# MLP blocks 1 to 3: input transposed on VectorE and placed by transfers on two queues

**Trace summary.** One profiled execution on the slowest core, in us unless ns is written; L12 is line 12 of the kernel. 1 busy time (PEld: TensorE's weight loads), 2 busy tenths in 40 slices (PEclk: granted clock), 3 DMA queues, 4 the chain that ended last, 5 costly groups with the idle time before them and its releaser, 6 DMA issues.

```text
span 984.3 us, 14878 instructions; the slowest of 8 cores (982.5 to 984.3 us)
## 1 busy us (share of the span) xinstructions
PE 965.0 (98%) x5342; PEld 496.6 (50%) x5342; DVE 404.4 (41%) x665; ACT 343.7 (35%) x612; POOL 34.8 (4%) x50
## 2 busy tenths in 40 slices
PE   5999999999999999999999999999999999999997
PEld 3555666776554544444444444444444444444443
DVE  3464233334558123565555542334323442334222
ACT  3564323112212851564544342233312341233211
POOL 3000000000000000010101000000000000000000
PEclk9999999999999999999999999999999999999999
DMA  9999304656669018759798992310142012310021
GB/s 198 223 210 174 66 1 57 107 91 102 113 102 195 2 26 130 141 104 221 141 203 166 187 182 65 108 43 1 44 129 77 10 43 65 89 62 1 1 86 65
DMA packets 52378, 99.14 MB, mean 101 GB/s; under 512 B 6705, under 2 KB 32561, under 8 KB 52306
## 3 DMA queue, kind: packets, MB, share of 16 engines
q0 software_dynamic: 32608, 46.45, 33.1%
q1 hardware_dynamic: 19696, 51.73, 16.8%
q10 hardware_dynamic: 2, 0.00, 0.0%
HBM read 127.78 MB, written 16.84 MB: 147 GB/s over the span
## 4 chain that ended last, share of the span: by engine, by line
PE 97%; DMA 2%; DVE 0%; issue 0%; ACT 0%; POOL 0%; DVEq 0%; ACTq 0%; POOLq 0%
PE ps L323 94%; PE ps L326 3%; DMA arena<-w_in 2%; DVE arena L356 0%; ACT arena L336 0%; POOL arena L359 0%; DVE arena L346 0%; ACT junkb L336 0%; DVEq L173 0%; DVE tmpA L339 0%; DVE sm L350 0%; DVEq L140 0%; ACTq L140 0%; DVE sm L339 0%; POOLq L152 0%
## 5 line engine op out<-in xcount | busy, mean ns | idle before, releaser
L323 PE MATMUL ps<-arena 128*128 128x512 bf16 (+2 forms) x4528 | 916.9, 364 | 5.7 <-DVE arena L356 2.9
L323 PEld LDWEIGHTS ps<-arena 128*128 128x128 bf16 x4528 | 449.2, 103 | 455.4 <-issue 7.2
L336 ACT ACTIVATE tmpA<-ps 128x512 f32<-128x512 f32 x226 | 133.6, 595 | 323.2 <-PE ps L323 308.6
L339 DVE TENSOR_TENSOR arena<-tmpA 128x512 bf16<-128x512 f32 x128 | 88.1, 691 | 112.4 <-ACT tmpA L336 112.3
L339 DVE TENSOR_TENSOR arena<-ps,tmpA 128x512 bf16<-128x512 f32 x64 | 43.8, 690 | 147.0 <-ACT tmpA L336 127.8
L336 ACT ACTIVATE junkb<-ps 128x512 bf16<-128x512 f32 x64 | 38.2, 597 | 162.5 <-DVE tmpA L339 105.8
L336 ACT ACTIVATE arena<-ps 128x512 bf16<-128x512 f32 (+2 forms) x74 | 49.5, 680 | 68.4 <-PE ps L323 34.1
L339 DVE TENSOR_TENSOR tmpA<-ps,gbt 128x512 f32<-128x512 f32 x64 | 44.1, 689 | 27.9 <-PE ps L323 27.6
L336 ACT ACTIVATE junkb<-arena 128x1024 bf16<-128x1024 f32 (+1 forms) x33 | 34.7, 1051 | 58.0 <-DMA arena<-out 48.8
L339 DVE TENSOR_TENSOR sm<-sm 128x1 f32<-128x1 f32 x32 | 5.1, 159 | 112.0 <-ACT junkb L336 112.0
L336 ACT ACT_TABLE_LOAD x35 | 44.9, 1283 | 11.3 <-DVE mv L656 3.1
(11 more groups left out here) (42 smaller groups left out, 183.3 us busy)
## 6 DMA issues: line engine op xcount, KB each, us to landing
arena<-xh SPq DMA_DIRECT2D x32, 512.0 KB, 9.3
arena<-w_ff POOLq DMA_DIRECT2D x16, 1024.0 KB, 25.6
out<-arena SPq DMA_DIRECT2D x31, 512.0 KB, 3.9
arena<-out SPq DMA_DIRECT2D x28, 512.0 KB, 5.0
arena<-convw POOLq DMA_DIRECT2D x16, 768.0 KB, 8.4
arena<-w_in POOLq DMA_DIRECT2D x4, 1024.0 KB, 66.7
arena<-w_in POOLq DMA_DIRECT2D x2, 2048.0 KB, 25.5
arena<-w_in POOLq DMA_DIRECT2D x4, 512.0 KB, 20.2
```

What stands on the lines that cost most here:

```text
L323: kb.op("pe", lambda e: e.matmul(out_ap, lhsT=lhsT, rhs=rhs, start=start, stop=stop, skip_group_check=skip), reads=reads, writes=writes)
L336: kb.op("act", lambda e: e.activation(out=out_ap, in_=in_ap, func=func, **kw), reads=reads, writes=writes)
L339: kb.op(eng, lambda e: e.tensor_tensor(out=out_ap, in0=in0, in1=in1, op=op), reads=reads, writes=writes)
```

**Starting point.**

- time, median of 3 runs: 986.33 us
- profiled execution: its own time: 985.9 us
- its span (slowest core): 984.3 us
- spans of the 8 cores: 982.5 to 984.3 us
- granted TensorE clock, mean of a core: 0.997 to 1.0
- busy: PE / DVE / ACT / POOL: 98% / 41% / 35% / 4%

**Reference program.**

```python
def rms_norm(x, g):
    xf = x.astype(jnp.float32)
    y = xf * lax.rsqrt(jnp.mean(xf * xf, axis=-1, keepdims=True) + RMS_EPS)
    return (y * g.astype(jnp.float32)).astype(x.dtype)

def reference(x, ...):
    ...
    h = h + rms_norm(merged @ w_o, mix_post_g)      # x: (4, 4096, 1024)
    v = rms_norm(h, mlp_pre_g)
    v = jnp.square(jax.nn.relu(v @ w_ff1)) @ w_ff2  # w_ff1 1024 x 4096, w_ff2 4096 x 1024
    h = h + rms_norm(v, mlp_post_g)
    return h
```

**Patch.** For blocks 1 to 3 the 8 transposing matmuls of each of the 12 tiles and the copies from PSUM go. A tile is now made of 32 tokens from each of the four 128-token groups of the block, loaded by four transfers of 32 rows. After the norm, one VectorE instruction transposes the 32 x 32 squares of the 128 x 1024 tile into another buffer of `xb`, and 16 transfers from SBUF to SBUF (32 partitions of 512 bytes each), by turns issued from SyncE and ScalarE, carry the pieces to `hT`. This is done at the first four half tiles of FF2 (before: at one of the two half tiles of each of the four tiles). `hT` is laid out anew for all blocks: 16 groups of 32 tokens, with the 8 slices of the model dimension inside a group, so a matmul of FF1 reads 16 runs of 32 elements, 256 elements apart, where it read one run of 512. Block 0 keeps the transposes on TensorE and writes the new layout.

```diff
--- before.py
+++ after.py
@@ -211,7 +211,7 @@
         wgc = aview(OFF_C, 8192, k=8, n=1024)
         XT_OFF = [OFF_C + 8192, OFF_C + 10240, OFF_S + 4096, OFF_S + 6144]
         xt = [aview(o, 2048).bitcast(F32) for o in XT_OFF]
-        hT = aview(OFF_S, 4096, k=8, t=512)
+        hT = aview(OFF_S, 4096, s=16, k=8, t=32)
         pwf = arena[:, OFF_Z:OFF_Z + Z_N].bitcast(F32).rearrange("p (k t) -> p k t", k=8)[:, :, 0:256]
         pws = xb[:, 0:2, :].rearrange("p b (k n) -> p (b k) n", k=4)
 
@@ -257,8 +257,14 @@
         kb.reg("wgc", (OFF_C, 8192))
         for b in range(4):
             kb.reg(("xt", b), (XT_OFF[b], 2048))
-            kb.reg(("hT", b), (OFF_S, 4096))
-        kb.disjoint([("hT", b) for b in range(4)])
+            kb.reg(("hTp", b), (OFF_S, 4096))
+            kb.reg(("xq", b), (XT_OFF[0], 2048))
+        HT = [("hT", x, q, c) for x in range(4) for q in range(4) for c in range(4)]
+        for k in HT:
+            kb.reg(k, (OFF_S, 4096))
+        kb.disjoint(HT)
+        kb.disjoint([("hTp", b) for b in range(4)])
+        kb.disjoint([("xq", b) for b in range(4)])
         for h in range(2):
             kb.reg(("xth", h), (XT_OFF[1] + h * 1024, 1024))
         kb.disjoint([("utm", h, r) for h in range(2) for r in range(16)])
@@ -379,6 +385,11 @@
             st["k"] = (k + 1) % 16
             return k
 
+        def next_xb():
+            bi = st["xi"]
+            st["xi"] = (bi + 1) % 3
+            return bi
+
         def rstd_col(P, k):
             ACT(sm[:P, 16 + k:17 + k], sm[:P, k:k + 1], AF.Sqrt, [("sm", k), "eps0"], [("sm", 16 + k)],
                 bias=epst[:P, 0:1], scale=1.0 / DM)
@@ -386,12 +397,12 @@
             return sm[:P, 32 + k:33 + k], ("sm", 32 + k)
 
         def norm_part(P, src_ap, src_key, gslot):
+            src_keys = src_key if isinstance(src_key, list) else [src_key]
             k = next_k()
-            bi = st["xi"]
-            st["xi"] = (bi + 1) % 3
-            ACT(junk[:P, :], src_ap, AF.Square, [src_key], ["junkb", ("sm", k)], accum=sm[:P, k:k + 1])
+            bi = next_xb()
+            ACT(junk[:P, :], src_ap, AF.Square, src_keys, ["junkb", ("sm", k)], accum=sm[:P, k:k + 1])
             rs, rsk = rstd_col(P, k)
-            STT(xb[:P, bi, :], src_ap, rs, gb[:P, gslot, :], ALU.mult, ALU.mult, [src_key, rsk, ("gb", gslot)], [("xb", bi)])
+            STT(xb[:P, bi, :], src_ap, rs, gb[:P, gslot, :], ALU.mult, ALU.mult, src_keys + [rsk, ("gb", gslot)], [("xb", bi)])
             return bi
 
         def transp_part(P, bi, evict):
@@ -826,9 +837,8 @@
             DMA("sp", xt[j % 4], xmain[j], [], [("xt", j % 4)])
 
         def h_transp(j, bi):
-            tl = j % 4
             transp_part(128, bi, lambda b, psb: COPY(
-                alt(), hT[:, :, tl * 128:(tl + 1) * 128], psb.rearrange("p (k t) -> p k t", k=8), [PSK(b)], [("hT", tl)]))
+                alt(), hT[:, 4 * j:4 * j + 4, :, :], psb.rearrange("p (k s t) -> p s k t", k=8, s=4), [PSK(b)], [("hTp", j)]))
 
         e_pend = []
 
@@ -865,24 +875,39 @@
         ff2_load(1, 2)
 
 
-        def s6_norm(j):
-            DMA("sp", xt[0], omain[j], [("outh", j)], [("xt", 0)])
-            return norm_part(128, xt[0], ("xt", 0), 0)
-
-        def ff1_unit(fc):
+        def s6_load(blk, x):
+            for q in range(4):
+                DMA("sp", xt[0][32 * q:32 * q + 32, :], omain[4 * blk + q][32 * x:32 * x + 32, :], [("outh", 4 * blk + q)], [("xq", q)])
+
+        def s6_norm():
+            return norm_part(128, xt[0], [("xq", q) for q in range(4)], 0)
+
+        def s6_transp(x, bi):
+            bo = next_xb()
+            kb.op("dve", lambda e: e.transpose(xb[:, bo, :].rearrange("p (c k t) -> p k c t", c=4, k=8),
+                                               xb[:, bi, :].rearrange("p (k c t) -> p k c t", k=8, c=4)),
+                  reads=[("xb", bi)], writes=[("xb", bo)])
+            return bo
+
+        def s6_spread(x, bo):
+            for q in range(4):
+                for c in range(4):
+                    DMA(("sp", "act")[c % 2], hT[32 * c:32 * c + 32, 4 * q + x, :, :].rearrange("p k t -> p (k t)"), xb[32 * q:32 * q + 32, bo, 256 * c:256 * c + 256],
+                        [("xb", bo)], [("hT", x, q, c)])
+
+        def ff1_unit(fc, hkeys):
             b = nb()
             c, fl = fc // 4, fc % 4
             wv = ff1_view(c)
             for kc in range(8):
-                MM(ps[:, b, :], wv[:, kc, fl * 128:(fl + 1) * 128], hT[:, kc, :], kc == 0, kc == 7,
-                   [("ff1", c)] + [("hT", t) for t in range(4)], [PSK(b)])
+                MM(ps[:, b, :], wv[:, kc, fl * 128:(fl + 1) * 128], hT[:, :, kc, :], kc == 0, kc == 7,
+                   [("ff1", c)] + (hkeys if kc in (0, 7) else []), [PSK(b)])
             t_i = nti(2)
             ACT(tmpA[:, t_i, :], ps[:, b, :], AF.Relu, [PSK(b)], [("tmpA", t_i)])
             TTOP("dve", h1v(fc), tmpA[:, t_i, :], tmpA[:, t_i, :], ALU.mult, [("tmpA", t_i)], [("h1", fc)])
 
-        fbi = {}
         for blk in range(4):
-            main = [lambda f=f: ff1_unit(f) for f in range(32)]
+            main = [lambda f=f: ff1_unit(f, HT if blk else [("hTp", b) for b in range(4)]) for f in range(32)]
             if blk == 0:
                 interleave(main[:12], [lambda i=i: e_tile(12 + i) for i in range(4)])
                 ff2_load(1, 0)
@@ -892,20 +917,24 @@
             for f in main[:-6]:
                 f()
             if blk < 3:
-                fbi[4 * blk + 4] = s6_norm(4 * blk + 4)
+                s6_load(blk + 1, 0)
+                bi = s6_norm()
             for f in main[-6:]:
                 f()
             for tl in range(4):
                 j = 4 * blk + tl
-                nj = j + 4
-                if nj < 16 and tl < 3:
-                    fbi[nj + 1] = s6_norm(nj + 1)
                 last = j == 15
                 DMA("sp", xt[1], omain[j], [("outh", j)], [("xth", 0), ("xth", 1)] if last else [("xt", 1)])
                 b2 = (nb(), nb())
                 for hh in range(2):
-                    if hh and nj < 16:
-                        h_transp(nj, fbi[nj])
+                    x = {(0, 0): 0, (0, 1): 1, (1, 0): 2, (1, 1): 3}.get((tl, hh))
+                    if blk < 3 and x is not None:
+                        if x < 3:
+                            s6_load(blk + 1, x + 1)
+                        bo = s6_transp(x, bi)
+                        s6_spread(x, bo)
+                        if x < 3:
+                            bi = s6_norm()
                     for fc in range(32):
                         MM(ps[:, b2[hh], :], h1v(fc)[:, tl * 128:(tl + 1) * 128], ff2_view(hh, fc // 8)[:, fc % 8, :],
                            fc == 0, fc == 31, [("h1", fc), ("ff2", hh, fc // 8)], [PSK(b2[hh])])
```

**Predicted.** The prediction took TensorE to be the limit where the change acts. From 986.33 us it took 5.4 us for the removed transposing matmuls and added 0.6 us for semaphore waits: 981.5 us, range 980.5 to 984.5 us.

**After the run.** New time over old: 0.9941, so faster.

The kernel after takes 980.63 us, the median of 4 runs (980.03 to 980.93), against 986.31 us (986.12 to 987.79) for the kernel before beside it: 5.7 us less, a ratio of 0.9941 with an interval of 0.9928 to 0.9953. It is faster, by 0.6%. Some executions run one die at a lower granted clock and last longer (1,169.92 us against 985.74 us for the kernel before); all medians in this document are of the other, undisturbed runs.

What follows compares the result with a forecast made beforehand.

Steps and rivals of the forecast that it cites:

- the limit: In the FF2 stages TensorE's matmuls follow each other without a gap, so what leaves its queue leaves the time.
- the term of 5.4 us: Eight transposing matmuls a tile leave TensorE's queue, 0.45 us a tile over twelve tiles: 5.4 us less.
- the 0.6 us of give-back: Where FF1 begins, TensorE waits on up to 16 transfer semaphores: 0.2 us for each of three blocks, a guess.
- The feared loss: FF1's 1,024 matmuls read runs of 32 elements; 5% slower would add 11 us, about 992 us; chance of slower 0.08.
- The added work: Load, norm, transpose and transfers on other engines: some 14 us a tile, at most about 56 us, ready when FF1 begins.
- The eight PSUM banks: During FF2 the queues of ScalarE and VectorE stall on the new path's waits, but PSUM's eight banks bridge that; no size.

**Why the time fell by 5.7 us, and where the prediction was off.**

**The main cause is TensorE's queue.** TensorE is the limit of the whole MLP, its matmuls following each other every 0.216 us. The kernel before put eight transposing matmuls between them at 12 tiles, 0.45 us a tile. The change takes them away, and 12 x 0.45 = 5.4 us is what the traces show to be gone. It was shown by putting 96 such matmuls back into the changed kernel, with everything else of the change left in: the time went to 985.49 us, 0.9998 (0.9988 to 1.0008) of the kernel before. The changed kernel on that chip took 980.10 us, 5.4 us less. The 12 copies from PSUM were not put back, so their removal is no part of the gain.

**What was right: the limit, and the term of 5.4 us.** The prediction took 0.45 us a tile from the starts of neighbouring groups, not from the 0.61 us that the group of eight shows as its length. The difference matters: the record of one of these matmuls lasts 0.219 us, but the next starts 0.056 us after it, so the 0.61 us counts the end of the last record, which the next matmul overlaps. 12 x 0.61 would have been 7.3 us. The TensorE: Matmul & The Clock Gate page of the Trainium skill (section "Wait — 56ns, not 53.3ns?") gives 56 ns between matmuls of 128 columns; the trace agrees, 0.45 us / 8. The VectorE: DVE Perf Modes page of the Trainium skill (section "The three transpose paths") lists 390 ns for a TensorE transpose of 128x128 bf16; in this queue one costs 56 ns, and the measurement decides.

**What was wrong: the 0.6 us of give-back.** The prediction added 0.2 us at the start of each of three blocks for waiting on up to 16 transfer semaphores instead of one or two, and so forecast 981.5 us. This term is zero, as far as a few tenths of a microsecond can be told. In the trace of the changed kernel TensorE is busy for 380.00 of the 380.00 us from 590 to 970 us, the three block starts included, on six of the eight cores (the other two show 378.79 us, with some 20 fewer matmul records and no wait). And with the VectorE transposes, the transfers and those waits all left out, so that the output was not the reference's, the span of a core averaged 977.6 us, against 977.8 and 977.4 us with them in two sessions; the kernel before has 983.0 us. Without the term the sum is 986.33 - 5.4 = 980.9 us, 0.3 us from the 980.63 us measured. The range was drawn from the wrong centre: its low end of 980.5 us lay only 0.4 us under the sum without the guess, when medians of the kernel before alone differ by more than that, 986.31, 985.74 and 985.72 us in three sets of runs. Scaled by the ratio, 0.9941 x 986.33 = 980.5 us, the result lies on that end. An allowance that no row showed, and a bound closer to the bare sum than the spread of the medians, is the step that failed.

**The feared loss: the strided input of FF1.** The prediction held against itself that runs of 32 elements might be read more slowly, 5% of which would have cost 11 us. The kernel before with the new layout alone took 985.84 us, a ratio of 1.0006 (0.9996 to 1.0016), and its 320 matmuls over a block's start took the same 69.23 us. The SBUF — State Buffer page of the Trainium skill (its note on SBUF "cachelines") pointed that way beforehand: it says that consecutive accesses to the same 16-byte line run at full bandwidth. A run of 32 bf16 elements is 64 bytes, four such lines, so by that rule it should cost no more than one long run. The run agrees.

**The added work: right that it is free, with luck in its size.** The prediction made the new path some 14 us a tile, 56 us at most in series against the 56 us of FF2, and trusted to overlap. It counted 5 us for the landing of the transfers and nothing for their issue. In the trace the landing is 1.9 us, and the issue of eight on ScalarE's queue is 5 to 9 us, during which ScalarE does nothing else. The two errors nearly cancel: the transposes of the four pieces start 11.5, 15.3 and 14.6 us apart. That is luck, and the third also stands behind VectorE's work on FF2's output. From the first transpose to the last landing the path takes 49.5 us in block 1 and is done 4 us before it is needed (2.5 to 5.4 us over all cores and blocks). With every transfer issued twice it took 82 us, TensorE stood still for 28.5 to 28.9 us in each of three blocks, and the kernel took 1,074.45 us. The path is free only while it is shorter than FF2.

**The eight PSUM banks do bridge the stalls, but by less than was thought.** ScalarE reads a tile's banks late when it has transfers to issue first. Without the transposes a tile uses two banks and not three, and TensorE doesn't wait. With the transposing matmuls put back in a bank of their own TensorE waited 5.0 us in all for ScalarE on the slowest core, on top of the 5.4 us of the matmuls, and the kernel was 1.0077 (1.0051 to 1.0103) of the kernel before, from only two undisturbed runs. Put back in no further bank, they brought no such wait. The kernel before has three banks a tile as well, and no such wait, and its ScalarE issues none of these transfers. So the new path of transfers and the removal of the TensorE transposes depend on each other: the one delays ScalarE, and the other frees the bank that makes the delay harmless.

**What stays open.** The gain was 5.7 us in one session and 5.6 us in the other, and the intervals hold both and the 5.4 us of the traces. Whether the 0.2 to 0.3 us between them is noise or lies elsewhere can't be told. No run shows why a small transfer holds its queue for half a microsecond.

**What to carry to other kernels.**

When one engine's queue is full from end to end, expect work taken out of it to be worth its distance from start to start, as it was here, and read that from neighbouring groups of the timeline. Work moved to other engines is free only up to a deadline, so work out the deadline: count issue time on each queue and what stands behind it in program order, not only the landing. Before adding an allowance that no row shows, ask whether the bare sum without it still lies well inside the range.

**What the runs showed of the hardware.**

- Issuing a transfer of 32 partitions x 512 bytes held its queue for a median of 0.54 us (ScalarE's) or 0.53 us (SyncE's); in rows of eight on ScalarE's queue it came to 0.62 to 1.10 us each (4.95 to 8.79 us for 8), waits included. Its landing was 1.9 us. The 512 KB loads and stores hold theirs for only 0.34 to 0.37 us, and the loads land in 3.8 us. Here the number of small transfers issued decided, not their bytes. The DMA: Bandwidth & Descriptors page of the Trainium skill (section "Issuing engines are not separate DMA queues") says that issuing on several engines saves only the issue time, which is usually small beside the transfer; here eight issues in a row take longer than the 1.9 us of a landing, and the second queue takes half of the issues, so "usually" does not hold for this case.
- A 32 x 32 block transpose of 128x1024 bf16 on VectorE took 1.24 us.
- Reading the moving operand in 16 runs of 32 bf16 elements, 512 bytes apart, cost a matmul of 512 columns nothing: 69.23 us for 320 matmuls, 256 of them with this input, as in the kernel before.
- Up to 16 semaphore waits ahead of a matmul cost TensorE nothing that the trace shows when all had been met before: it was busy for 380.00 of 380.00 us over three block starts.
- After 28.9 us without a matmul TensorE's granted clock was 0.50, 1.2 GHz, and it came back to 1.00; each of the three such restarts cost 1.9 to 2.8 us of work.
